# Gated linear recurrence: both halves of every level's factors and the keys' product move from GpSimd to VectorE

### What is the reference?

```python
def gla_chunk(state, inp):
    q, k, v, g = inp
    bcum = jnp.cumsum(g, axis=2)
    inter = jnp.einsum('bhtk,bhkv->bhtv', q * jnp.exp(bcum), state)
    diff = jnp.where(causal[...], bcum[:, :, :, None, :] - bcum[:, :, None, :, :], -jnp.inf)
    att = jnp.einsum('bhtk,bhtsk,bhsk->bhts', q, jnp.exp(diff), k)
    o = inter + jnp.einsum('bhts,bhsv->bhtv', att, v)
    blast = bcum[:, :, -1:, :]
    new_state = jnp.exp(blast[:, :, 0, :])[..., None] * state \
        + jnp.einsum('bhsk,bhsv->bhkv', k * jnp.exp(blast - bcum), v)
    return new_state, o
```

### What does the change do?

POOL's loop over the levels goes away. In its place the two first low parts of outputs (last head only) and the addition of the sample states stand directly behind the scaling. On DVE each `upper` is followed by the same product of the lower halves with the keys, with waits for the second exponential and for the keys; the keys' product for the state update comes after pick 6 and before pick 7. Nothing else moves, and nothing more or less is computed.

```diff
@@ POOL, head @@
-                for l in range(LEVELS):
-                    half = P >> (l + 1)
-                    pool.wait_ge(exped, 17 * h + (2 * l + 2))
-                    if l == 1:
-                        wait(pool, og_done, h)
-                    if l >= 2:
-                        pool.wait_ge(att_summed, 8 * h + l)
-                    nc.gpsimd.tensor_tensor(halves(z[:, l % 2, 0:SEQ], half)[:, :, 0, :],
-                                            halves(dd[:, l % 2, 0:SEQ], half)[:, :, 0, :],
-                                            halves(k[:, 0:SEQ], half)[:, :, 0, :], ALU.mult).then_inc(zp_done, 1)
-                    if is_last(h) and l in (3, 4):
-                        out_lo(l - 3)
-                    if l == 2:
-
-                        pool.wait_ge(outer, 2 * h + 2)
-                        pool.wait_ge(sin_scaled, h + 1)
-                        nc.gpsimd.tensor_tensor(ns[:, :, :], ns[:, :, :], sin[:, :, :], ALU.add) \
-                          .then_inc(ns_done, 1)
-                pool.wait_ge(exped, 17 * h + 15)
-                pool.wait_ge(att_summed, 8 * h + 7)
-                nc.gpsimd.tensor_tensor(z[:, 1, 0:SEQ], dd[:, 1, 0:SEQ], k[:, 0:SEQ], ALU.mult) \
-                  .then_inc(zp_done, 1)
+                if is_last(h):
+                    out_lo(0)
+                    out_lo(1)
+                pool.wait_ge(outer, 2 * h + 2)
+                pool.wait_ge(sin_scaled, h + 1)
+                nc.gpsimd.tensor_tensor(ns[:, :, :], ns[:, :, :], sin[:, :, :], ALU.add) \
+                  .then_inc(ns_done, 1)
@@ DVE, upper(l) @@
                                             halves(q[:, 0:SEQ], half)[:, :, 1, :], ALU.mult).then_inc(z_done, 1)
+                    dve.wait_ge(exped, 17 * h + (2 * l + 2))
+                    dve.wait_ge(k_done, h + 1)
+                    nc.vector.tensor_tensor(halves(z[:, l % 2, 0:SEQ], half)[:, :, 0, :],
+                                            halves(dd[:, l % 2, 0:SEQ], half)[:, :, 0, :],
+                                            halves(k[:, 0:SEQ], half)[:, :, 0, :], ALU.mult).then_inc(zp_done, 1)
@@ DVE, head, before pick(LEVELS) @@
+                dve.wait_ge(exped, 17 * h + 15)
+                dve.wait_ge(att_summed, 8 * h + 7)
+                nc.vector.tensor_tensor(z[:, 1, 0:SEQ], dd[:, 1, 0:SEQ], k[:, 0:SEQ], ALU.mult) \
+                  .then_inc(zp_done, 1)
                 pick(LEVELS)
```

### What does the profiler show before the change?

How to read it: one execution, slowest core, us unless ns; L and a number is a source line. 1 busy time by engine, 2 the same in 40 slices (tenths; PEclk the granted TensorE clock), 3 DMA queues, 4 the chain that set the end, 5 groups by cost and what they waited for, 6 DMA issues and landing times. The chain is left out here.

```text
span 2404.7 us, 47436 instructions
## 1 busy us (share of the span) xinstructions
PE 2279.9 (95%) x17886; PEld 1889.8 (79%) x17886; DVE 1245.0 (52%) x1971; ACT 1099.6 (46%) x1874; POOL 726.5 (30%) x810
## 2 busy tenths in 40 slices
PE   7999999999989999999987989999999999999999
PEld 7956666666688999999976979989997676666658
DVE  4134556566443667766666155675212355655552
ACT  4155544554344444545553146664212654445541
POOL 1234322333030223322224314552321532322311
PEclk9999999999999999999987999999999999999999
DMA  4020433434332111111102211111113033434333
GB/s 162 18 76 4 127 111 107 116 100 117 114 113 72 46 55 39 54 55 47 54 21 78 74 45 40 42 46 53 62 36 134 13 92 111 119 97 116 110 106 141
DMA packets 104282, 187.69 MB, mean 78 GB/s; under 512 B 15722, under 2 KB 84332, under 8 KB 102916
## 3 DMA queue, kind: packets, MB, share of 16 engines
q1 hardware_dynamic: 104068, 184.81, 24.6%
HBM read 164.84 MB, written 19.92 MB: 77 GB/s over the span
## 5 line engine op out<-in xcount | busy, mean ns | idle before, releaser
L1617 POOL TENSOR_TENSOR latents_t_lo<-pages_t,latents_t_hi 128x256 fp32r<-128x256 f32 x256 | 187.7, 733 | 551.7 <-ACT latents_t_hi L1858 551.0
L2020 DVE TENSOR_REDUCE sums<-w_uq 128x8 f32<-128x512 f32 x256 | 175.2, 684 | 264.5 <-ACT w_uq L1866 264.2
L1866 ACT ACTIVATE w_uq<-ps 128x512 f32<-128x512 f32 x256 | 152.8, 597 | 211.3 <-PE ps L1702 210.5
L2323 PE MATMUL ps<-src_hi,w_hi 128*128 128x344 f32 x720 | 240.4, 334 | 3.0 <-ACT normed L2479 2.6
L1702 PE MATMUL ps<-w_uk_hi,latents_t_hi 128*128 128x512 f32 x512 | 236.6, 462 | 1.2 <-POOL latents_t_lo L1617 1.2
L2323 PE MATMUL ps<-src_hi,w_lo 128*128 128x344 f32 x720 | 231.6, 322 | 0.0
L2323 PE MATMUL ps<-src_lo,w_hi 128*128 128x344 f32 x720 | 231.4, 321 | 0.0
L1702 PE MATMUL ps<-w_uk_lo,latents_t_hi 128*128 128x512 f32 x512 | 204.0, 398 | 0.0
L1702 PE MATMUL ps<-w_uk_hi,latents_t_lo 128*128 128x512 f32 x512 | 203.6, 398 | 0.0
L1875 ACT ACTIVATE latents<-ps,bias,rq 128x256 f32<-128x256 f32 (+7 forms) x128 | 106.1, 829 | 131.2 <-DVE bias L2034 117.5
L831 PE MATMUL ps<-carried_src,w_hi 128*128 128x344 f32 x816 | 153.4, 324 | 11.5 <-DVE carried_src L887 9.2
(11 more groups left out here) (375 smaller groups left out, 5382.5 us busy)
## 6 DMA issues: line engine op xcount, KB each, us to landing
pages_t<-in_pages_t SPq DMA_DIRECT2D x256, 208.0 KB, 2.6
pages<-in_pages SPq DMA_DIRECT2D x256, 128.0 KB, 2.1
w_slots<-in_w_hgrn SPq DMA_DIRECT2D x30, 512.0 KB, 3.6
w_slots<-in_w_mla_in SPq DMA_DIRECT2D x17, 512.0 KB, 3.6
x_home<-residual SPq DMA_DIRECT2D x2, 4128.0 KB, 14.8
w_slots<-in_w_rg SPq DMA_DIRECT2D x14, 512.0 KB, 3.4
residual<-in_x SPq DMA_DIRECT2D x8, 516.0 KB, 8.6
residual<-in_x SPq DMA_DIRECT2D x1, 4128.0 KB, 13.6
```

The costliest lines, as they stand in the source:

```text
L1617: nc.gpsimd.tensor_tensor(lat_lo[:, g % DEPTH, :, :].rearrange("p k t -> p (k t)"), ring[:, g % RING, 0:KVL], lat_hi[:, g % DEPTH, :, :].r ...
L1866: nc.scalar.activation(sq[:, g % 2, :], keys(g), ACT.Square).then_inc(squared, 1)
L2020: nc.vector.tensor_reduce(ss[:, b % 2, p, :], sq[:, g % 2, :].rearrange("p (h d) -> p h d", h=H), AX.X, ALU.add).then_inc(ssum, 1)
L2323: mm = nc.tensor.matmul(bank[:, 0:TT], w[:, slot, kk, :], x[:, kk, cols], start=(kk == 0 and m == 0), stop=(kk == KD - 1 and m == 2))
```

### How long did it take before?

| what | us |
|---|---|
| median of 3 runs | 2405.84 |
| lowest and highest | 2404.24, 2407.06 |
| the profiled execution, its own time | 2406.53 |
| its span in the trace | 2404.7 |

### What was expected?

PE bounds heads 0 to 6, DVE's queue the last head. Level 3 lateness 7.8 + 0.1, last head 2.5 and clock 4.7 make 15.1 us on the profiled 2406.53: 2421.6, or 2421 by the median; range 2407 to 2429.

### What happened to the run time?

Change in run time: +0.47%.

The changed kernel takes 2418.49 us, the median of five runs from 2410.66 to 2422.05; the kernel before, run beside it, takes 2405.84 (2403.65 to 2410.53). The ratio, worked out over all runs of both and not from the two medians (which alone would give 1.0053), is **1.0047, with an interval of 1.0025 to 1.0069**: about 0.5% slower.

What follows compares the result with a forecast made beforehand.

Steps and rivals of the forecast that it cites:

- Parts 1 and 2: DVE takes seven lower products and the keys' product, 5.3 us a head, the latter covered; PE's level 1 stays put.
- Part 3: Level 2: POOL's addition runs between differences 2 and 3, so PE's level 2 comes 2.8 us later, waiting 3.4.
- The rival in which DVE keeps its turn: Addition waits until pick 2, differences 2 and 3 go through; PE 0.2 us late a head, 2409.5 by median; chance 0.12.
- Part 4: Level 3: its 1.49 us wait goes, PE ends 1.3 late a head in heads 1 to 6; head 0 only 0.1.
- The relief rival: Addition falls into time DVE doesn't need; level 3 comes 0.9 us early a head; 2402, or 2398; chance 0.10.
- Part 5: Last head, where DVE's length counts: 5.3 - 10.1 + 7.9 = 3.1, less an idle 0.5 used, about 2.5 us lost.
- the walk: Last head's DVE queue followed step by step: four long POOL operations that stay make DVE stand 7.9 us.
- the 10.1: Last head: us DVE no longer stands for POOL on differences (4.3), upper products (3.5) and low parts (2.3).
- Part 6: PE's clock falls behind level 2's new wait, 1.6 us each, in three of six heads: 4.7, between none and 9.4.
- the clock rival: PE's clock falls in every head: 2426, and 2430 with the last head at its dear end; chance 0.07.

Runs made afterwards that it cites:

- the filled wait: Changed kernel with 18 PE matmuls of 344 columns added before level 2, where PE would wait: 2424.09 us, ratio 1.0061.
- the work ahead of level 1: Changed kernel with the addition after level 3, plus five PE matmuls of 344 columns before level 1: 2407.01 us, ratio 0.9992.
- the fastest correct version: Changed kernel with outer products behind pick 3, addition behind level 4 (last head: level 3), next weight's low part behind level 1's products: 2399.46 us, ratio 0.9961.

### Why was the prediction right, point by point?

I forecast 2421, between 2407 and 2429, and slower with a chance of 0.78; 2418.49 was measured.

**Parts 1 and 2, the moved products, were right.** A lower product takes 0.68 on DVE, 0.60 from start to start, and level 1 stays where it was (its wait 0.64 in place of 0.57). That the keys' product is covered was shown by the kernel that has it on POOL again.

**Part 3, the addition, was right in place and size.** Which engine's instruction goes next was the open step of the whole prediction. The addition's row of 3.29 and the pair of 4.54 answer it, for every one of heads 1 to 6: POOL's waiting instruction goes ahead of DVE's next. Level 2 was to come 2.8 later with a wait of 3.4; it came 2.84 later, with 3.39. The rival in which DVE keeps its turn fell with this.

**Part 4, level 3, was right too.** Head 2 shows it alone: level 2 at 24.50 from the head's start in place of 21.65, level 3 at 29.18 in place of 27.81. That is 2.85, of which 1.48 comes back, and 1.37 late against a forecast of 1.3. The rows of before (POOL's scaling in head 2, PE's levels 1 and 2; level 3 is in the earlier trace rows) and the scaling of after:

```profile
901.53 1.90 POOL L2615 TENSOR_TENSOR sample_in<-sample_in,decay 128x1024 f32<-128x1024 f32 x1 [20.49 <-DVE decay L2649]
917.91 0.70 PE L2378 MATMUL ps<-normed 128*32 128x32 f32 x32 [0.86 <-POOL normed L2625]
923.18 0.75 PE L2378 MATMUL ps<-normed 128*32 128x32 f32 x64 [0.61 <-POOL normed L2625]
...
897.53 1.90 POOL L2615 TENSOR_TENSOR sample_in<-sample_in,decay 128x1024 f32<-128x1024 f32 x1 [47.34 <-DVE decay L2634]
```

Heads 1, 2 and 6 are 1.3 to 1.4 longer, head 0 not at all (0.1 forecast). The relief rival was wrong for the kernel as it is, but it comes true with the addition out of that place: 2404.67 behind level 3 and 2397.30 cut small, against 2407.95 of the kernel before beside them.

The Trainium skill (GPSIMD Engine Reference, Engine selection) would have these products on VectorE. For the single product the rows agree: 0.68 on VectorE against 1.28 us on GpSimd where it stands for nothing (1135.28 in head 5 before) and 1.6 where it does; for the kernel they show a ratio of 1.0047 with POOL's remaining addition in this place and 0.9984 with it behind level 3.

**Part 5, the last head, was mis-sized.** All four of POOL's long operations stood where the walk had put them: ahead of upper 1, half beside pick 2 (so ahead of difference 3), ahead of upper 3 and ahead of lower 3. DVE, last head:

```profile
1261.38 2.90 DVE L2692 TENSOR_TENSOR normed<-normed,q 128x512 f32<-128x512 f32 x1
...
1271.85 2.23 DVE L2647 TENSOR_TENSOR normed<-decay_sums 128x1024 f32<-128x1024 f32 x1
1274.00 2.83 DVE L2692 TENSOR_TENSOR normed<-normed,q 128x512 f32<-128x512 f32 x1
1276.76 2.84 DVE L2697 TENSOR_TENSOR normed<-normed,k 128x512 f32<-128x512 f32 x1
```

Less 0.68, or 1.13 for the difference, they stood 2.2, 1.1, 2.15 and 2.15: 7.6 in place of 7.9. From upper 0 to the first chunk state it is 41.11 us before (1251.04 to 1292.15) and 42.86 after, so 1.75 more and not 2.5 (2.6 by the terms, 3.1 less 0.5); most of the rest of that gap is relief that the 10.1 from the earlier trace rows had left out, on two rows that are in none of its groups: the decayed queries took 1.48 and the subtraction for the keys 1.32 before, both 1.21 after. And the 1.75 never reached the time. The head's next step is the chunk products. PE in the kernel before, their first and last group:

```profile
1294.88 0.68 PE L2423 MATMUL ps<-att,v 128*128 128x128 f32 x4 [3.19 <-DVE states L2775]
...
1299.70 0.39 PE L2425 MATMUL ps<-normed,states 128*128 128x128 f32 x2
```

and after:

```profile
1300.97 0.68 PE L2423 MATMUL ps<-att,v 128*128 128x128 f32 x4 [1.56 <-DVE states L2769]
...
1304.17 0.39 PE L2425 MATMUL ps<-normed,states 128*128 128x128 f32 x2
```

In these two executions, before's ran mostly at the lower clock (1295.6 to 1299.0 at 0.50) and took 5.2 us; after's didn't at all, and took 3.6. That gave 1.6 back, and the last head is longer by 0.1. My working followed DVE to the chunk states and didn't look at the clock behind them.

**Part 6, the clock, was right in kind, but too dear and not in its picture.** I had three of six heads fall, each at 1.6 us. All six fell; but in four the stretch lies ahead of the wait of level 2, where it costs nothing, and the two behind it cost 2.9 - 1.35, some 1.5 each: 3.0 in place of 4.7. In before's execution head 4 had had a fall of its own (69.55 long), so its difference is -0.1: another 1.4 that the working, which counted falls of after alone, didn't give back. Why the stretch ahead of level 2 comes in all these heads is not settled: it isn't the wait of level 2, which the filled wait shows and the kernel with the addition after level 3, and the work ahead of level 1 left half of them.

So the layer's 9.8 are 6 x 1.35 = 8.1 by Part 4, 3.0 by Part 6, less 1.4 for before's own fall, and 0.1 in the last head. 15.1 was forecast for the sum; what was too much in it are the last head's 2.5 and 3.1 of the clock's 4.7 (1.7 for fewer and cheaper falls on the path, 1.4 for before's own). The medians differ by 12.65 on the first chip and by 9.9 on the second; what of the first lies outside the layer, in falls that come and go from one execution to the next, no single profile shows. So the place and the size of the main loss were foreseen, but that 2421 came within 3 us of 2418.49 is in part luck: by the layer alone the sum was 5.3 too high.

Three figures of the working beside the sum don't follow from its own terms. With Part 5's -4.8 in place of 2.5 the relief rival's second time is 2395, not 2398; with +4.2 in place of 2.5 the clock rival's is 2427, not 2430. And by Part 4 the relief decides where the addition costs difference 3 less than 0.95 (2.25 less the 1.3 that PE is late), not less than 1.3.

### What carries over to other kernels?

When work leaves GpSimd for VectorE, ask where the GpSimd instructions that stay will now start: one long two-input instruction that is released between two of VectorE's holds up everything queued behind it for its whole length, and a wait put ahead of it, so that it falls where nobody waits for VectorE, can turn the loss into a gain. Engine sums don't show this: POOL lost 111 us and DVE gained 25, and the kernel became slower. Before a fall of TensorE's clock is priced, see whether it lies ahead of a wait that another engine ends, where it was free as long as the wait was the longer, or behind it, where it cost 1.5 us here.

### What was unexpected in the hardware?

**The falls keep step with the loop.** In the kernel with the addition after level 3 the stretches at 0.50 begin at 849.7, 918.0, 986.2, 1054.5, 1122.8 and 1191.0, 68.2 to 68.3 apart, and heads 1 to 4, into which the first four fall, are 68.3 to 68.4 long: the fall comes at the same step of each. Which of the two sets the pace is not shown: in the fastest correct version, with heads of 67.8 to 68.0, the falls of heads 1 to 3 are 68.3 apart all the same, so that they come 0.3 to 0.4 us later in each head, and head 4 has none. Shortening DVE's queue thus gave less than the waits it removed: in that version 1.5 us a head where the clock stayed up (66.56 against 68.1), 0.1 to 0.3 where it didn't.

**A short GpSimd instruction between two of VectorE's costs nearly nothing.** The addition of 128 x 8 has a row of 1.11 and leaves the pair of differences at 2.35, as if it weren't there.
